# Second expert's rows in halves of their own, transposed amid the first expert's products; third gather ahead of the slot scatters

### Which function is being tuned?

```python
gl = xf @ w_rg + b_rg                      # 4 groups
g = jnp.argmax(gl, axis=-1)
el = (xf @ w_re + b_re).reshape(-1, N_GROUPS, EXPERTS_PER_GROUP)
el_g = jnp.take_along_axis(el, g[:, None, None], axis=1)[:, 0]
top_v, top_i = lax.top_k(el_g, TOP_K)      # 2 experts of the group
...
for e in range(N_EXPERTS):
    h = jax.nn.silu(xf @ w_gate[e]) * (xf @ w_up[e])       # 1024 x 512 each
    y = y + combine[:, e:e + 1] * (h @ w_down[e])          # 512 x 1024
```

### What does the change do?

The second expert's rows get `hi` and `lo` halves of their own, `x1hi` and `x1lo`, in a free part of the same tiles. Their transposes move from behind the first expert's four units to between its second and third; the splits of these rows move up in ScalarE's and VectorE's order, and ScalarE makes one weight unit's `hi` ahead of the first silu. On GpSimd the third gather, which waits for these transposes, moves ahead of the ten slot scatters.

```diff
@@ -173,6 +173,8 @@
         xhi, xlo = (s[:, X_AT:HT_AT].rearrange("p (c n) -> p c n", c=DC) for s in (act_hi, act_lo))
         thi, tlo = (s[:, HT_AT:P_AT].rearrange("p (c n) -> p c n", c=CB) for s in (act_hi, act_lo))
         phi, plo = (s[:, P_AT:P_AT + 2 * TOKENS].rearrange("p (c n) -> p c n", c=2) for s in (act_hi, act_lo))
+        X1_AT = P_AT + 2 * TOKENS
+        x1hi, x1lo = (s[:, X1_AT:X1_AT + DC * P].rearrange("p (c n) -> p c n", c=DC) for s in (act_hi, act_lo))
         xg = two[:, 0:D]
         res = two[:, D:2 * D]
         stn = two[:, 0:2 * C].rearrange("p (i c) -> p i c", i=2)
@@ -413,6 +415,10 @@
             signal, value = used(n)
             eng.wait_ge(signal, value + 6 * d)
 
+        def expert_rows(e0):
+
+            return (x1hi, x1lo) if e0 == 1 else (xhi, xlo)
+
         def step_unit(e0, k):
 
             return N_STEP + 6 * (e0 - 1) + k
@@ -731,6 +737,7 @@
             nc.gpsimd.indirect_dma_start(xg, None, normed, bass.IndirectOffsetOnAxis(lists[:, 0, 0:1], 0),
                                          bounds_check=last_token, oob_is_err=False).then_inc(gathered, 16)
             gather(1)
+            gather(2)
             g.wait_ge(slots_clear, 16)
             g.wait_ge(slot_at, 1)
             for t in range(TILES):
@@ -739,7 +746,6 @@
                         slots, bass.IndirectOffsetOnAxis(pos[0:rows(t), t, k:k + 1], 0),
                         pays[0:rows(t), t, k, :], None).then_inc(slots_out, 16)
 
-            gather(2)
             step(1)
             with g.Fori(0, STEPS - 5) as d:
                 step(2, d)
@@ -988,7 +994,7 @@
 
             def gather_high(e0, d=0):
                 act.wait_ge(g_ps, e0 + 1 + d)
-                copy(xhi, pair[1][:, :].rearrange("p (c n) -> p c n", c=DC)).then_inc(g_hi, 1)
+                copy(expert_rows(e0)[0], pair[1][:, :].rearrange("p (c n) -> p c n", c=DC)).then_inc(g_hi, 1)
 
             def silu_of(e0, d=0):
                 wait_used(act, N_MOE + 1 if e0 == 0 else step_unit(e0, 1), d)
@@ -1011,9 +1017,9 @@
                 if e0 == 0:
                     split_high(N_MOE + 2)
                     split_high(N_MOE + 3)
+                    gather_high(1)
+                    split_high(N_STEP)
                     silu_of(0)
-                    split_high(N_STEP)
-                    gather_high(1)
                     split_high(N_STEP + 1)
                     hidden_high(0)
                     return
@@ -1440,7 +1446,8 @@
 
             def gather_low(e0, d=0):
                 v.wait_ge(g_hi, e0 + 1 + d)
-                nc.vector.tensor_tensor(xlo, pair[1][:, :].rearrange("p (c n) -> p c n", c=DC), xhi.bitcast(F32),
+                to_hi, to_lo = expert_rows(e0)
+                nc.vector.tensor_tensor(to_lo, pair[1][:, :].rearrange("p (c n) -> p c n", c=DC), to_hi.bitcast(F32),
                                         ALU.subtract).then_inc(g_lo, 1)
 
             def hidden_low(e0, d=0):
@@ -1459,9 +1466,9 @@
                 if e0 == 0:
                     split_low(N_MOE + 2)
                     split_low(N_MOE + 3)
+                    gather_low(1)
                     split_low(N_STEP)
                     hidden(0)
-                    gather_low(1)
                     split_low(N_STEP + 1)
                     hidden_low(0)
                     return
@@ -1882,12 +1889,15 @@
                 pe.wait_ge(g_lo, e0 + 1 + d)
                 if e0 > 0:
                     pe.wait_ge(hid_done, e0 + d)
+                rows_hi, rows_lo = expert_rows(e0)
                 for k in range(4):
+                    if e0 == 0 and k == 2:
+                        transpose_gathered(1)
                     wait_unit(n + k, d)
                     w_hi, w_lo = unit(n + k, DC // 2)
                     for c in range(DC // 2):
                         at = (k % 2) * (DC // 2) + c
-                        ins = split_product(bank[k // 2], xhi[:, at, :], xlo[:, at, :], w_hi[:, c, :], w_lo[:, c, :],
+                        ins = split_product(bank[k // 2], rows_hi[:, at, :], rows_lo[:, at, :], w_hi[:, c, :], w_lo[:, c, :],
                                             at == 0, at == DC - 1)
                     ins.then_inc(pe_unit, 1)
 
@@ -1918,7 +1928,7 @@
 
             def step(e0, d=0):
                 gate_up(N_MOE if e0 == 0 else step_unit(e0, 0), e0, d)
-                if e0 < STEPS - 1:
+                if 0 < e0 < STEPS - 1:
                     transpose_gathered(e0 + 1, d)
                 if e0 > 0:
                     down(step_unit(e0, 4), e0 - 1, d)
```

### What did one profiled run look like?

One profiled execution on the slowest core, in us unless ns is written; L12 is line 12 of the kernel. 1 busy time (PEld: TensorE's weight loads), 2 busy tenths in 40 slices (PEclk: granted clock), 3 DMA queues, 4 the chain that ended last, 5 costly groups with the idle time before them and its releaser, 6 DMA issues.

```text
span 656.1 us, 10323 instructions
## 1 busy us (share of the span) xinstructions
PE 603.6 (92%) x3672; PEld 532.9 (81%) x3672; DVE 512.8 (78%) x565; ACT 361.8 (55%) x368; POOL 194.4 (30%) x200
## 2 busy tenths in 40 slices
PE   3899999978899999889999999999999999649994
PEld 3899999957899977678888888888888888449994
DVE  4779998995412388879999999999999999397545
ACT  6612222536131544767787778777777777344343
POOL 7065646952000004802222222222122211112004
PEclk9799999968989978999999999999999999859997
DMA  9986220053321125699999999999999999580003
GB/s 256 282 259 218 68 93 35 1 201 116 109 97 65 57 90 188 172 396 395 396 391 381 395 349 392 378 385 367 385 381 376 377 368 366 162 290 6 1 2 144
DMA packets 81115, 154.02 MB, mean 235 GB/s; under 512 B 8411, under 2 KB 30515, under 8 KB 80627
## 3 DMA queue, kind: packets, MB, share of 16 engines
q1 hardware_dynamic: 73675, 138.98, 59.6%
q0 software_dynamic: 5520, 9.56, 3.9%
q10 hardware_dynamic: 1888, 5.05, 2.2%
HBM read 147.90 MB, written 14.41 MB: 247 GB/s over the span
## 4 chain that ended last, share of the span: by engine, by line
PE 81%; DVE 8%; DMA 3%; issue 2%; SPq 2%; ACT 2%; POOL 1%; POOLq 0%; ACTq 0%; DVEq 0%
PE pair L1607 22%; PE pair L1609 22%; PE pair L1608 21%; PE pair L1654 8%; PE pair L1618 3%; DVE pair L1200 3%; DMA two<-normed,gidx 1%; SPq L447 1%; PE pair L1802 1%; PE pair L1899 1%; DVE lo L1154 1%; DMA two<-in_state_conv 1%; PE pair L1760 1%; DMA two<-normed,lists 1%; DVE conv L1211 1%
## 5 line engine op out<-in xcount | busy, mean ns | idle before, releaser
L1607 PE MATMUL pair<-hi,act_hi 128*128 128x512 f32 (+2 forms) x828 | 290.4, 351 | 7.9 <-issue 4.5
L1609 PE MATMUL pair<-hi,act_lo 128*128 128x512 f32 (+2 forms) x828 | 283.5, 342 | 0.0
L1608 PE MATMUL pair<-lo,act_hi 128*128 128x512 f32 (+2 forms) x828 | 283.2, 342 | 0.0
L1154 DVE TENSOR_TENSOR lo<-raw,hi 128x2048 fp32r<-128x2048 f32 x111 | 251.4, 2291 | 31.3 <-ACT hi L810 31.2
L810 ACT ACTIVATE hi<-raw 128x2048 fp32r<-128x2048 f32 x119 | 225.0, 1917 | 55.9 <-PE pair L1609 31.9
L1607 PEld LDWEIGHTS pair<-hi,act_hi 128*128 128x128 f32 (+1 forms) x828 | 155.3, 188 | 30.9 <-issue 6.7
L1609 PEld LDWEIGHTS pair<-hi,act_lo 128*128 128x128 f32 (+1 forms) x828 | 155.1, 187 | 18.2
L1608 PEld LDWEIGHTS pair<-lo,act_hi 128*128 128x128 f32 (+1 forms) x828 | 155.6, 188 | 15.8
L721 POOL DMA_INDIRECT pairs<-two,sidx x17 | 42.9, 2524 | 111.7 <-DVE two L1456 111.7
L1200 DVE SCALAR_TENSOR_TENSOR pair<-conv,vecs,pair 128x512 f32<-128x512 f32 x112 | 74.9, 748 | 0.0
L810 ACT ACTIVATE act_hi<-pair 128x1024 fp32r<-128x1024 f32 (+3 forms) x50 | 38.3, 781 | 59.7 <-PE pair L1618 33.2
(11 more groups left out here) (211 smaller groups left out, 522.8 us busy)
## 6 DMA issues: line engine op xcount, KB each, us to landing
raw<-in_w_exp_gate SPq DMA_DIRECT2D x34, 1024.0 KB, 9.8
raw<-in_w_exp_up SPq DMA_DIRECT2D x34, 1024.0 KB, 9.3
raw<-in_w_exp_down SPq DMA_DIRECT2D x34, 1024.0 KB, 10.1
h<-in_x_prompt SPq DMA_DIRECT2D x8, 512.0 KB, 6.9
raw<-in_w_in SPq DMA_DIRECT2D x8, 512.0 KB, 9.2
raw<-in_w_in SPq DMA_DIRECT2D x4, 1024.0 KB, 8.5
raw<-in_w_out SPq DMA_DIRECT2D x4, 1024.0 KB
raw<-in_w_ple_gate SPq DMA_DIRECT2D x4, 1024.0 KB, 9.7
```

The source lines that it names most:

```text
L1154: nc.vector.tensor_tensor(lo[:, n % SPLIT, :], raw[:, n % RAW, :], hi[:, n % SPLIT, :].bitcast(F32), ALU.subtract).then_inc(lo_dve, 1)
L1607: mm(out_, x_hi, w_hi, start=start, stop=False)
L1608: mm(out_, x_hi, w_lo, start=False, stop=False)
L1609: return mm(out_, x_lo, w_hi, start=False, stop=stop)
```

### What were the times without the change?

| | |
|---|---|
| median of three runs | 659.95 us |
| profiled execution | 657.82 us, span 656.1 us |
| PE busy | 603.6 us (92%) |
| DVE, ACT, POOL busy | 512.8, 361.8, 194.4 us |
| chain that ended last | PE 81%, DVE 8%, DMA 3%, issue 2%, SPq 2% |
| 292 to 310 us (one expert step) | PE busy 18.00, DVE 16.55, ACT 13.69 us; granted clock 1.00; 398 GB/s |
| 274 to 280 us | PE busy 6.00 us, 187 GB/s |
| 280 to 286 us | PE busy 4.08 us, 390 GB/s |
| 560 to 564, 564 to 568 us | PE busy 1.41, then 4.00 us; granted clock 0.92, then 0.65 |

### What was predicted before the run?

TensorE was taken to bound the 17 expert steps, so only the third step's start could move. Later start 1.1, later units 1.2 and clock 0.7 summed to 3.0 us slower: 663.0 us, range 660.3 to 666.5.

### Faster or slower?

Change in run time: +1.6%.

The kernel with the change takes 669.94 us (median of four runs, 668.06 to 674.99), against 660.02 us before in the same comparison (659.7 to 660.43). The ratio is 1.0158, with a 95% interval of 1.0112 to 1.0203: 9.9 us slower, where 3 were forecast. The profiled execution of the kernel after took 670.3 us, with a span of 668.5 us. The one before took 657.82 us, 2.2 us under its median, so the two traces lie 12.4 us apart in span.

A forecast was written before the change was run, and what follows sets the result against it.

The forecast's parts named there:

- The direction: Whole kernel: the change makes it slower, by 3.0 us; chance of slower 0.68, within 0.2% 0.19, faster 0.13.
- the path: Ahead of the third step: the wait ending at the gather now ends at the weights behind the scatters, 4 us long.
- near 289 us: Third step's start if only the earlier transposes and gather counted: about 289 us and not 292.1.
- issue of the third gather: GpSimd: the third gather goes out at about 264.9 us, instead of 275.4 before.
- from there to the list load: Third gather's issue to SyncE's slots list load: the earlier stretch's 18.9 us carried over, giving 283.8 us.
- list load to first weights: SyncE: the third step's first weights follow the list load by 0.84 us, at 284.7 us.
- first weights, issue to landing: Third step's first weight unit: about 4.3 us to land, estimated from the traffic after the issue at 275.48.
- two splits: First unit of the third step: 1.9 us for ScalarE's split and 2.3 us for VectorE's.
- The clock: TensorE after the idle stretch: 0.7 us allowed for a dip of the granted clock.
- weights that land one by one at the DMA's pace: Third step's units behind the first, with VectorE nearly full: priced at 1.2 us more.
- The gain that was hoped for: Faster case: scatters take 1.2 us apiece, weights land in time, step at about 289.5 us, kernel 657.4 us; chance 0.13.

### Why was the prediction wrong?

The direction and the path were right, the size was not: 3.0 us slower were forecast, in a range up to 666.5 us, and 9.9 us were measured, at 669.94 us.

**The main cause.** The ten scatters of the slot list stand behind the third gather now, and SyncE issues no weight of the third step before all ten have landed. SyncE's load of the slot list, which follows the last scatter and comes ahead of these weights, moved from 274.64 to 289.41 us, TensorE stood idle for 11.7 us ahead of the third step, and its clock was halved when it went on. With the third gather put back behind the scatters, and all else of the change kept, the kernel took 661.46 us against 661.6 before, a ratio of 0.9993. With the gather alone moved, and the transposes left where they were, it took 677.38 us. So the harm is in the gather's place, and the early transposes soften it, by letting the gather go out 3.9 us sooner.

**What held.** The forecast said that the wait would change from the gather to the weights behind the scatters, and named the chain piece by piece: gather, scatters, list load, first weights, two splits. The trace of the kernel after shows that chain. It also said that without it the third step would begin near 289 us, 3 us earlier than before. With the third step's weights loaded ahead of SyncE's wait, and all else of the change kept, the transposes at that step's end came 3.6 us earlier than before, and the kernel took 663.92 us: the next step's weights then met the same wait.

**The terms that were mis-sized.** The forecast took the stretch from the second gather's issue to the list load in the trace before, 18.9 us, moved it behind the third gather, and added the landing of the first weight unit and its two halves by ScalarE and VectorE. So the third step was forecast at 293.2 us; it began at 301.5 us. The 8.3 us divide as follows.

| term | forecast | measured | missing |
|---|---|---|---|
| issue of the third gather | 264.9 | 266.4 | 1.5 |
| from there to the list load | 18.9 | 23.0 | 4.1 |
| list load to first weights | 0.84 | 0.94 | 0.1 |
| first weights, issue to landing | 4.3 | 6.8 | 2.5 |
| two splits | 4.2 | 4.3 | 0.1 |

The step that failed most is the one that carried 18.9 us over as if the stretch had a length of its own: it measured 23.0. It holds ten scatters, and a scatter that starts during one of VectorE's `lo` splits (the subtraction that makes a weight unit's `lo` half) is held until that split ends and takes another 0.84 to 0.87 us. Where the scatters stood before, VectorE was partly at small operations of the router, and three of the ten were held by splits (2.00, 1.90 and 1.90 us); two more took 1.37 and 1.08 us, ending about 0.9 us after short VectorE operations with both inputs in SBUF that they had started under. Where the scatters stand now, six are held by splits. With eight splits of the first two steps taking one input from PSUM instead of both from SBUF, in a kernel that leaves out their right results, all ten took 0.90 to 1.03 us each, 12.4 us in all instead of 20.4, and the kernel took 663.83 us, against 661.6 before the change. The Trainium skill has such a mechanism, on the page "SBUF — State Buffer", section "Who interferes with whom": a VectorE instruction with two SBUF inputs contends with a GpSimd instruction that reads SBUF, and the contended port pair is an exclusive lock. This case agrees for the indirect scatters, with 2.0 to 2.5 us beside 0.9 to 1.0. The same section has a probe in which `tensor_tensor` did not stall a DMA; here it does hold up the scatters, and the measurement decides. That it is the scatter's read of its offsets in SBUF that is held, no run here shows. The trace before already held the pattern, and the forecast used the mean.

The landing of 4.3 us was an estimate from the traffic after the issue. The DMA moved 245 GB/s in these 4.3 us before the change, which is 1.05 MB, one unit, so the estimate gave all of it to the first unit. In the kernel after it moved 288 GB/s in the 6.8 us from the first unit's issue to its landing, 1.96 MB, so that unit shared the DMA, with the units issued behind it and with the fourth gather, issued at 289.09 us. How much each of them took is not separated; with the splits reading PSUM the first unit landed after 5.2 us. The third gather was issued 1.5 us late because it waits for the second rows' transposes, and in their new place these came up before the second gather's rows had landed, 8.6 us after its issue; the forecast had put that landing at about 7.

**The clock.** 0.7 us were allowed and 2.6 us came. From the third step's first product to the set of transposes near its end, the fourth of the kernel, it takes 13.64 us in the kernel after and 11.00 before. The chain of waits of the kernel after shows why:

```profile
301.47 0.79 PE pair L1614
302.26 0.43 PE pair L1615
...
306.53 0.43 PE pair L1616
...
307.55 0.23 PE pair L1616
```

A product takes 0.43 us until about 307 us and 0.23 behind it, that is, the granted clock was 0.50 and then 1.00, 1.2 and 2.4 GHz. It fell during the 11.7 us in which TensorE did nothing. Shorter idle stretches go either way: 1.9 to 2.3 us in the traces before and after left it at 1.00, while products 0.43 us apart, for 3 us or so, followed 2.81 us of idling with the third gather put back, and 2.20 us with the splits reading PSUM. The Trainium skill, on the page "TensorE: Matmul & The Clock Gate", section "What's actually happening", gives the same two levels, the lower one after idling.

**The sum in the trace.** The fourth set of transposes stands 49.57 us behind the first before and 61.65 after: 9.44 us for the late start of the third step and 2.64 for the clock. Another 0.3 us come later. The forecast also had 1.2 us for weights that land one by one at the DMA's pace. In the kernel after TensorE does not wait for a unit behind the first, but with the splits reading PSUM it idled 2.20 us for one, so that wait was put at a real place and did not come up in this trace. The whole, 12.4 us, is the difference of the two traces; of the medians it is 9.9 us. The profiled run before lay 2.2 us under its median, and the unchanged kernel itself ran from 657.35 to 663.86 us in 25 further runs. The 2.5 us between trace and median are not traced further.

**The gain that was hoped for.** It was at most 3.6 us, and it does not reach the end. With the weights of two steps loaded ahead of SyncE's wait the kernel with the change took 661.0 us against 660.96 before. In its trace, of a lead of 3.5 us at the third set of transposes, 1.7 went to the fourth gather, which waits behind the same scatters. The rest went over the later steps, where ScalarE waited 21.5 us in all for weights.

### What carries over to other kernels?

Before moving work ahead of a group on one queue, list who waits for the last of that group, here a SyncE wait that also gates loads that have nothing to do with the list. Do not carry the length of a stretch over to another place as a constant: look at each instruction in it, and if its durations fall into two groups, find what runs on the other engines under the long ones. A stall removed early is worth only what the other resources, here the gather queue and the weight loads, can follow.

### What did the runs show of the hardware?

- An indirect scatter on GpSimd that starts during a VectorE subtraction with both inputs in SBUF ends 0.84 to 0.91 us after that subtraction; under one with an input from PSUM it takes 0.90 to 1.03 us. The VectorE subtraction is hardly slowed: 2.29 to 2.37 us beside held scatters, 2.29 beside free ones.
- TensorE came back from 11.7 us of idling at 0.43 us a product instead of 0.23, for some 5.5 us. After 2.20 and 2.81 us of idling in two of the runs its products were 0.43 us apart for about 3 us; after 1.92 and 2.34 us in the traces after and before they were not.
- The first of six 1 MB loads issued within 7.2 us, beside a gather of 512 KB, landed 6.8 us after its issue, when 1.96 MB had moved in all.
